# Another order at the entry of a block-inversion phase: pair products between block groups, the root spread in whole float32, side products one level apart

### Which function is being tuned?

```
S = S*w_t + sa (x) b_t + v_t (x) k_t,   sa = -S kk_t,   y_t = S r_t      (per head, both directions)
yn = (y - mean) * rsqrt(var + eps) * lnx_g + lnx_b                       (group norm over a head)
coef = sum(r * kd * r_k);  out = (yn + coef * v) * g
```

### Which lines change?

PE's `advance` begins with the g products of blocks 0 and 1, then come the variance, the first decay product, the coefficients, the u products of blocks 0 and 1, the g products of blocks 2 and 3, the first rate product, the u products of blocks 2 and 3 and the spread. In level 1 the u products of blocks 0 and 1 so precede the g products of 2 and 3. The second rate product moves from level 4 to between the two joins. The spread takes the root as one float32 operand in four products instead of a high and a low part in eight, and `root_high`, `root_low`, `pick_r` with their DVE instructions go. ACT copies g of blocks 0 and 1 ahead of `root_y`, and `tanh_rate(j, 1)` moves behind the join copies. On DVE blocks 2 and 3 are masked and turned one after the other, the reciprocal and the bonus come next, and `scan` and `centre` of the next pair move behind the level 1 inverses and `scale_y`. POOL and SP keep their order.

```diff
             def spread_root(e):
                 pe.wait_ge(S["rec_ready"], e + 1)
                 pe.wait_ge(S["bonus_ready"], e + 1)
-                if e == 0:
-                    pe.wait_ge(S["pick_ready"], 1)
                 for q in range(4):
-                    dst = k.ps[:, 4 + q // 2, QT * (q % 2):QT * (q % 2 + 1)]
-                    pe.matmul(dst, pick_r[:, q, :], root_high[:, :], start=True, stop=False)
-                    mm = pe.matmul(dst, pick_r[:, q, :], root_low[:, :], start=False, stop=True)
+                    mm = pe.matmul(k.ps[:, 4 + q // 2, QT * (q % 2):QT * (q % 2 + 1)], sums.pick[:, q, :], root[:, :], start=True, stop=True)
...
+                if inverting:
+                    g_products(i, 1, 0)
+                    g_products(i, 1, 1)
                 if reading:
                     variance(e)
                 if preparing:
                     lora_decay(j, 0)
-                for l in range(1, JOIN):
+                if reading:
+                    coefficients(e)
+                if inverting:
+                    u_products(i, 1, 0)
+                    u_products(i, 1, 1)
+                    g_products(i, 1, 2)
+                    g_products(i, 1, 3)
+                if preparing:
+                    lora_rate(j, 0)
+                if inverting:
+                    u_products(i, 1, 2)
+                    u_products(i, 1, 3)
+                if reading:
+                    spread_root(e)
+                for l in range(2, JOIN):
...
-                    if preparing and l == 4:
-                        lora_rate(j, 1)
...
                 if inverting:
                     for c in range(4):
                         join_first(i, c)
+                if preparing:
+                    lora_rate(j, 1)
+                if inverting:
                     for c in range(4):
                         join_second(i, c)
```

ACT, and then DVE:

```diff
                 if reading:
                     square_y(e)
+                if inverting:
+                    copy_g(i, 1, 0)
+                    copy_g(i, 1, 1)
+                if reading:
                     root_y(e)
                 if preparing:
                     tanh_decay(j, 0)
                 if inverting:
-                    for c in range(4):
-                        copy_g(i, 1, c)
+                    copy_g(i, 1, 2)
+                    copy_g(i, 1, 3)
...
-                if preparing:
-                    tanh_rate(j, 1)
...
                     for c in range(4):
                         copy_join(i, c)
                 if preparing:
+                    tanh_rate(j, 1)
                     linear_rate(j, 1)
...
-                dve.reciprocal(root[:, :], root[:, :])
-                dve.drain()
-                dve.tensor_scalar(root_high[:, :], root[:, :], 1.0, None, ALU.mult)
-                dve.drain()
-                dve.tensor_tensor(root_low[:, :], root[:, :], root_high[:, :].bitcast(F32), ALU.subtract).then_inc(S["rec_ready"], 1)
+                dve.reciprocal(root[:, :], root[:, :]).then_inc(S["rec_ready"], 1)
...
-                    first_level(i, 2)
-                    first_level(i, 3)
-                    dve.drain()
-                    turn_first(i, 2)
-                    turn_first(i, 3)
-                if preparing:
-                    scan(j, 0)
+                    for c in (2, 3):
+                        first_level(i, c)
+                        dve.drain()
+                        turn_first(i, c)
                 if reading:
                     invert_root(e)
                     bonus(e)
                 if inverting:
                     for c in range(4):
                         inverse(i, 1, c)
-                if preparing:
-                    centre(j, 0)
                 if reading:
                     scale_y(e)
+                if preparing:
+                    scan(j, 0)
+                    centre(j, 0)
...
-            sums.wait(dve)
-            dve.tensor_scalar(pick_r[:, :, :], sums.pick[:, :, :], 1.0, None, ALU.mult).then_inc(S["pick_ready"], 1)
```

More of the change, by code:

```diff
@@ L2552, in rwkv_pairs @@
         wa_high, wa_low = st.sb("wa_high", [P, 2, 2 * P], F32R), st.sb("wa_low", [P, 2, 2 * P], F32R)
-        blank, pick_r = st.sb("blank", [P, P], F32R), st.sb("pick_r", [P, 4, P], F32R)
+        blank = st.sb("blank", [P, P], F32R)
         complement, within = st.sb("complement", [P, PAIRS]), st.sb("within", [P, NCH * (RC + 1)])
@@ L2575, in rwkv_pairs @@
         t1, root = st.sb("t1", [P, TOK]), st.sb("root", [P, QT])
-        root_high, root_low = st.sb("root_high", [P, QT], F32R), st.sb("root_low", [P, QT], F32R)
         S = {n: st.sem(n) for n in (
@@ L2583, in rwkv_pairs @@
             "y_copied", "var_done", "root_ready", "rec_ready", "spread_done", "scaled",
-            "affine_done", "coef_done", "bonus_ready", "added", "rates_done", "centre_ready", "pick_ready",
+            "affine_done", "coef_done", "bonus_ready", "added", "rates_done", "centre_ready",
             "wa_high_ready", "wa_split", "gate_done", "out_done")}
@@ L2812, in advance @@
                     lora_decay(j, 0)
-                for l in range(1, JOIN):
-                    if inverting:
-                        g_products(i, l, 0)
-                        g_products(i, l, 1)
-                    if reading and l == 1:
-                        coefficients(e)
-                    if inverting:
-                        g_products(i, l, 2)
-                        g_products(i, l, 3)
-                    if preparing and l == 1:
-                        lora_rate(j, 0)
+                if reading:
[13 more added lines that the diff above has]
+                for l in range(2, JOIN):
+                    if inverting:
+                        for c in range(4):
+                            g_products(i, l, c)
                     if preparing and l == 3:
                         lora_decay(j, 1)
-                    if preparing and l == 4:
-                        lora_rate(j, 1)
                     if inverting:
@@ L2830, in advance @@
                         u_products(i, l, 1)
-                    if reading and l == 1:
-                        spread_root(e)
                     if reading and l == 2:
@@ L3061, in advance @@
                 if inverting:
-                    copy_g(i, 4, 0)
-                    copy_g(i, 4, 1)
-                if preparing:
-                    tanh_rate(j, 1)
-                if inverting:
-                    copy_g(i, 4, 2)
-                    copy_g(i, 4, 3)
+                    for c in range(4):
+                        copy_g(i, 4, c)
                     for c in range(4):
```

### What did one profiled run look like?

The page is one execution under the profiler, slowest core; times in us unless marked ns, Lnnn a source line. Parts: engine busy times, 40 slices in busy tenths (PEclk is TensorE's granted clock), DMA queues, the critical chain, the costliest instruction groups (busy, mean ns, idle before and its releaser), DMA issues. The chain is left out here.

```text
span 4285.9 us, 77448 instructions
## 1 busy us (share of the span) xinstructions
PE 3965.7 (93%) x32782; PEld 3303.3 (77%) x32782; DVE 1375.1 (32%) x2736; ACT 1225.9 (29%) x2118; POOL 1268.8 (30%) x669
## 2 busy tenths in 40 slices
PE   7988899999989999979699999889999989998997
PEld 5776788888777677758588988778888868766886
DVE  2327211111444211165455555432111140443112
ACT  1215211111345322232233333222111132543222
POOL 0211222222324343322122222222222222553442
PEclk6999999999999999989777677799999989998998
DMA  8210232232200434322201000113223211112222
GB/s 303 65 34 11 89 110 92 89 117 82 76 9 31 152 127 158 127 98 109 74 20 24 24 24 26 42 59 118 106 91 118 84 55 59 36 36 79 98 83 74
DMA packets 119177, 343.50 MB, mean 80 GB/s; under 512 B 34031, under 2 KB 40559, under 8 KB 118511
## 3 DMA queue, kind: packets, MB, share of 16 engines
q1 hardware_dynamic: 118895, 339.40, 23.0%
HBM read 324.55 MB, written 16.93 MB: 80 GB/s over the span
## 5 line engine op out<-in xcount | busy, mean ns | idle before, releaser
L204 POOL TENSOR_TENSOR feed_low<-ring,feed_high 128x1024 fp32r<-128x1024 f32 (+1 forms) x240 | 627.4, 2615 | 1375.7 <-ACT feed_high L197 1281.7
L221 PE MATMUL ps<-hn_high,feed_high 128*128 128x512 f32 (+1 forms) x2112 | 760.5, 360 | 24.1 <-DVE hn_low L827 13.8
L221 PE MATMUL ps<-hn_low,feed_high 128*128 128x512 f32 (+1 forms) x2112 | 753.1, 357 | 0.0
L221 PE MATMUL ps<-hn_high,feed_low 128*128 128x512 f32 (+1 forms) x2112 | 751.8, 356 | 0.0
L221 PEld LDWEIGHTS ps<-hn_high,feed_high 128*128 128x128 f32 x2112 | 402.1, 190 | 111.9 <-issue 23.4
L221 PEld LDWEIGHTS ps<-hn_high,feed_low 128*128 128x128 f32 x2112 | 401.9, 190 | 57.2
L221 PEld LDWEIGHTS ps<-hn_low,feed_high 128*128 128x128 f32 x2112 | 402.5, 191 | 54.9
L1298 DVE TENSOR_TENSOR ps<-feed_gate,ps 128x768 f32<-128x768 f32 (+1 forms) x88 | 73.0, 829 | 1009.9 <-PE ps L221 1009.1
L197 ACT ACTIVATE feed_high<-ring 128x1024 fp32r<-128x1024 f32 (+1 forms) x240 | 272.7, 1138 | 378.8 <-PE ps L221 378.8
L221 PE MATMUL ps<-feed_hid_high,feed_high 128*128 128x512 f32 (+1 forms) x1056 | 380.7, 360 | 0.0
L221 PE MATMUL ps<-feed_hid_low,feed_high 128*128 128x512 f32 (+1 forms) x1056 | 377.4, 357 | 0.0
(11 more groups left out here) (530 smaller groups left out, 7505.1 us busy)
## 6 DMA issues: line engine op xcount, KB each, us to landing
feed_side_ring<-in_ada SPq DMA_DIRECT2D x144, 512.0 KB, 5.8
ring<-in_ffn_g SPq DMA_DIRECT2D x88, 512.0 KB, 3.5
ring<-in_ffn_u SPq DMA_DIRECT2D x88, 512.0 KB, 3.5
ring<-in_ffn_d SPq DMA_DIRECT2D x64, 704.0 KB, 4.1
ring<-in_ada SPq DMA_DIRECT2D x48, 512.0 KB, 5.2
ring<-in_od_in SPq DMA_DIRECT2D x24, 512.0 KB, 3.4
ring<-in_ev_in SPq DMA_DIRECT2D x23, 512.0 KB, 4.4
ring<-in_even_in SPq DMA_DIRECT2D x20, 512.0 KB, 3.6
```

Of the source, the lines that this page charges most:

```text
L204: pool.tensor_tensor(self.low[:, j % self.slots, 0:w], feed.ring[:, slot, 0:w], self.high[:, j % self.slots, 0:w].bitcast(F32), ALU.subtra ...
L221: mm = pe.matmul(dst, weights[a], values[b], start=first and n == 0, stop=last and n == 2)
```

### What were the times without the change?

| what | us |
|---|---|
| median of 3 runs (lowest, highest) | 4267.31 (4243.4, 4297.15) |
| the profiled execution's own time | 4287.69 |
| its span | 4285.9 |
| mean granted clock of TensorE, share of full speed | 0.909 |

### What was predicted before the run?

PE, 93% busy, was taken as the bound, its clock deciding; -29.6 - 5 + 1 + 2.5 + 0.3 gave -31 us, off the median 4267.3: 4236 us, range 4200 to 4276.

### Faster or slower?

The kernel needs nearly the same time, 0.41% less.

The kernel after takes 4245.95 us (median of 20 runs, 4233.74 to 4256.48), the kernel before 4266.59 beside it (20 runs, 4243.4 to 4297.18). The ratio is 0.9959 with a 95% interval of 0.9943 to 0.9975. That is 20.6 us by the medians, and 11 to 24 by the interval, where 31 were forecast; the time lies in the predicted range and within 2%. The runs of the kernel after lie within 23 us of each other, those of before within 54.

A forecast was written before the change was run, and what follows sets the result against it.

The forecast's parts named there:

- The steps of pairs 1 to 4: From PE's last triangle product (R) to level 3: begins at R+21.8 against 27.1 to 33.5, saving 29.6 us in all.
- the +0.5 a pair for the join: End of phase, pairs 0 to 4: longer wait for ACT's last join costs 0.5 us each, 2.5 in all.
- the terms for the six pairs: Inversion phases: -29.6 us for pairs 1 to 4, -5 pair 0, +1 pair 5, +2.5 at the phase ends.
- the same 31 us off the median: Whole kernel: the 31 us saving counted from the profiled execution, subtracted from the median 4267.3 to give 4236 us.
- Pair 5: +1: Entry of pair 5: PE waits 1.8 us for the root, clock falls as early or earlier; costs 1 us.
- Pair 0: Entry of pair 0, which reads nothing: level 3 between 19 and 21.5 us, from 25.7; 5 us saved.
- Rival B: Before the coefficients: late root fells the clock once idle time reaches 1.0 us; +21 us, 4288 us; chance 0.17.
- Rival A: From R to level 3: clock falls as early as before, only gaps close; about -3 us, 4264 us; chance 0.15.
- Rival D: Before level 3: POOL's masks or DVE's chain later still; +1 to +2 us a pair, 4244 us; within forecast's 0.53.
- Rival C: Level 3: PE keeps 2.4 GHz past it, 4 us less in each of five pairs; 4216 us; chance 0.12.
- I count nothing: DVE before the spread: removing the root's split (0.9 us with drains) saves nothing, since PE no longer waits for DVE.
- The spread itself: PE's spread with one float32 root: 1.47 us against 1.2 for eight split products at full clock, +0.3 us.

The follow-up runs named there:

- DVE's order alone: Kernel before with only DVE's new order: mask and turn block by block, scan and centring behind `scale_y`; 4264.6 us, ratio 1.0015.
- masks first in before: Kernel before with one edit on POOL: the four masks of level 3 ahead of the first rates; 4267.48 us, ratio 0.9997.
- The gap alone: Kernel before with only PE's g products of blocks 0 and 1 moved ahead of the variance; 4273.97 us, ratio 1.0030.
- masks first: Kernel after with POOL's masks of level 3 ahead of its rates of the next pair; 4211.71 us, ratio 0.9865.
- the last version: Kernel after with level 3 masks before rates, second rate product in level 4, root before g copies, scan and centring early; 4209.62 us, ratio 0.9859.

### Why was the prediction right in kind and half too large?

**The steps of pairs 1 to 4 held, a little short.** Level 3 was put at R+21.8 and began at R+22.6 (24.2 in pair 2). PE starts with L2749 at R without idle time. The wait for the root was put at 0.6 and is 0.46; no wait before the spread; PE was to wait 2.7 us for POOL and waits 3.00; the clock was to be above 0.8 and is 0.93 to 1.00. The last join was put at 1.2 to 1.6 and is 1.48. The second part grew from 31.7 to 32.5, and putting the rate product back took 0.4 of these 0.8 away: the +0.5 a pair for the join has the right size. The other 0.4 I didn't count. It stands also in DVE's order alone (32.1), which has before's end but whose level 3 begins on POOL's late masks too; so it seems to go with those masks, and no run takes them away alone while the clock stays as it is.

**The pair sum came close by luck.** In the profiled executions it fell by 34.3 us, and the terms for the six pairs (-29.6 - 5 + 1 + 2.5) make -31.1. But pairs 1 to 4 saved 21.4 where 27.6 were forecast: 3.2 are the 0.8 at level 3, 1.6 the clock fall of pair 2, 1.4 the longer second part. Pair 5, forecast to lose 1, hid this.

**What failed: the step "the same 31 us off the median".** The 31 were counted from one execution, 20.4 us above the median. The second profile shows that its pair 2 held 6.4 us of clock loss which comes in some executions and not in others. In the four profiled executions that keep the 1.0 us wait at R (the kernel before twice, DVE alone, masks first in before), the fall within 4 us of R came in 5 of the 16 pairs 1 to 4; in two the clock stayed low to the recurrence (65.2 us), in three it came back some 27 us later (56.7 to 58.0 us). I had taken this as pair 2's normal case. In the nine profiled executions of after and of versions on top of it, it came in 1 of 36, and was over after 3.4 us. The three profiled executions in before's PE and DVE order lie at +20.4, -8.4 and +16.8 us from the medians of their kernels, 9.6 above on average; that of after lies at +1.7. Take 8 us of that off the 29 by which their mean pair sum (345.3) exceeds 316.3, and 21 are left, as measured. That this is all of the difference isn't shown: it is a sum over three executions that scatter by 29 us. The gap alone and DVE alone give the same warning: pair sums of 331 in one execution each, and medians no better than before's.

**Pair 5: +1 was wrong, and it saved 9.4.** I had PE wait 1.8 us for the root and lose the clock there. It waits 1.70, and the clock stays at 1.00 until R+25.6. Timeline of pair 5 (R is 2639.3):

```profile
2642.86 1.56 PE L2721 MATMUL ps<-rwkv_kds,rwkv_bones 128*128 128x512 f32 x4 [1.70 <-ACT rwkv_root L3029]
...
2657.39 2.79 PE L2749 MATMUL ps<-rwkv_x,rwkv_ct 64*64 64x32 f32 x90
```

In before the clock of pair 5 fell at R+6.9 and R+9.7 in the two executions, behind a wait of 1.65 us for DVE's turn that ended at R+6.2; in after that wait is gone. With the first g alone the pair already took 42.8 us in its one execution, though with waits of 0.91, 1.90 and 1.18 us, so why it keeps the clock stays open. Pair 0 saved 3.5 where 4.5 (5 less 0.5) were forecast.

**Rival B** rested on a point of decision, 1.0 us idle at the coefficients. The point is refuted from both sides. Pair 5 idled 1.70 there and kept the clock, as it did in five of the six executions with this wait (not with DVE's order undone). Pair 2 idled 0.47 and lost it, but only for 3.4 us; the same wait cost nothing in the other 23 pairs 1 to 4 of those six executions. The timeline and three windows of pair 2:

```profile
2337.13 2.81 PE L2721 MATMUL ps<-rwkv_kds,rwkv_bones 128*128 128x512 f32 x4 [0.47 <-ACT rwkv_root L3029]
2339.87 1.95 PE L2758 MATMUL ps<-rwkv_g,rwkv_xd 64*64 64x32 f32 x48
```

```profile
2336.50:2337.50 1.00, 0.53 (x3) 0.38 (x2) 0.93 (x2) 0.97 (x3) 1.00 (x2) 0.89 0.00 0
2340.00:2341.00 1.00, 1.00 (x26) 1.00 (x28) 1.00 (x2) 0.20 (x1) 0.00 (x0) 0.65 0.00 0
2341.00:2342.00 1.00, 1.00 (x40) 1.00 (x39) 0.98 (x2) 0.00 (x0) 0.00 (x0) 1.00 0.00 0
```

The coefficients took 2.81 us instead of 1.56, then PE was back at 2.4 GHz and the pair had lost 1.6 us in all, not the 11 that B had. So a fall is not always for good: this one was over after 3.4 us. That an early fall is cheap in the new order and dear in the old (back after 27 us or not at all) is what the profiles show; which feature of the order decides it, I did not isolate.

**Rival A** is refuted by the windows. **Rival D** is in part what happened: PE could start 1.79 us after the first mask of level 3 began, not the 1.0 of my sum, and the rates began at R+17.4, not 17.0; its 4244 us is near the measured time, but it doesn't explain the gap between profile and median. **Rival C** didn't happen in after, but its mechanism is real: masks first brought just it. I had its price at 4 us a pair and it is 6 to 6.5 in the second part. I had named POOL's masks as what caps the gain, and then wrote that level 3 "hardly depends" on when the clock falls. That is true of the start of level 3 and hid what the wait costs behind it.

**"I count nothing" for the split of the root** was wrong by 0.7 us a pair. DVE's chain (split, scale, scan, subtraction) leads over ACT and POOL to the wait at level 3, so of 1.26 us put on DVE 0.7 came out at level 3. I had judged it by the spread, which doesn't wait for DVE any more.

**The spread itself** I had at +0.3, from 1.2 us for the split one; it takes 1.07 at full clock. By the Trainium skill ("FP8 and Floating Point Precision", TensorE Precision Notes) a true float32 product is four passes, from which I had the estimate that the whole spread is 0.6 us dearer than the split one. The runs show 0.43 at full clock, between that and the 0.3 that I took from the rows. By the start of level 3 DVE's saving outweighs it; in the time the two versions are the same.

**A small misreading:** the fall of pair 3 that I put at 2475.7 is at 2475.5 by the clock of its row, still inside the wait for the bonus.

**Moving scan and centring on DVE** I took as cover for the spread. It wasn't needed: undone, PE still doesn't wait there, and level 3 starts 1.7 us earlier. Undone one at a time on top of after, the whole spread (0.9958), the late rate product (0.9951), ACT's root behind the copies (0.9963) and DVE's order (0.9949) each leave the gain of 0.9959 where it is. What remains as its cause is PE's order at the entry (g ahead of the variance, and the u products of blocks 0 and 1 between the coefficients and the next g). The first g alone moves the gap to DVE's turn; the u products between, without the first g, were not tried by themselves, nor was PE's order with all the rest undone at once.

### What carries over to other kernels?

Where PE's clock reacts to its waits, price a wait by what runs behind it, and look for the next one that takes its place: each of the single repairs on the old order gave nothing here or cost a little (0.9997 to 1.0030), the new order gave 0.4%, and the move on POOL that is worth nothing alone gave 0.9% on top. Follow the wait that is now last back through every engine before an operation on an idle engine is put down as free. And profile the kernel before more than once before one stretch of it is taken as what the change will save; one profile of the version doesn't settle it either.

### What did the runs show of the hardware?

- The clock came back inside the phase: 3.4 us after it fell in pair 2 of after, and likewise in one pair of the last version (R+10.5 to R+13.9) and in pair 5 with DVE's order undone (R+4.0 to R+7.4). I had only counted on falls that last.
- Idle time alone doesn't tell a fall: 1.70 us in pair 5 without one in five executions and with one in a sixth, 0.47 in pair 2 with one, and no more than 0.1 in pair 3 of the last version with one.
- POOL and DVE stretch each other. Four masks of level 3 took 3.85 us in pair 4 of before and take 5.31 in pair 3 of after and 6.08 with masks first. Each took 1.00 us in before. The first of them begins at 2457.48 in after and PE goes on at 2459.27, 1.8 us later; DVE's L3147 beside it takes 1.75 us, against 0.95 for the same operation in the run with the gap alone. So 0.8 of the 3.00 us that PE waits are this.
- The kernel before has medians of 4268.44, 4257.67 and 4264.2 us on three chips. The 11 us between them are half of what this change is worth. Its runs on one chip scatter by 37 to 47 us, so how much of the 11 is the chip isn't shown.
